# Gate products in column tiles, a first run of products of ones, and a last product in pieces, in a one-launch transformer layer

### What does this kernel compute?

```python
hn = rmsnorm(x, norm_mix)
proj = hn @ w_in                     # q, k | v | o | 8 gate columns (input, forget)
qk = silu(causal_dwconv(qk, conv_w)) # 4 taps
h = x + mlstm(q, k, v, o, gates) @ w_out          # 4 heads, 1024 positions, D = 1024
h = h + cross_attn(rmsnorm(h), rmsnorm(mem))      # 256 memory rows
h = h + (silu(rmsnorm(h) @ w_gate) * (rmsnorm(h) @ w_up)) @ w_down
out = rmsnorm(h, norm_final)
```

### What does the change do?

- The gate products take the raw float32 x and a gate weight already multiplied by the norm's gain. Row block k of a chunk goes to output partitions 32k to 32k+7 of the bank, so the four products of a chunk write four column tiles. `fold` now adds the four.
- TensorE begins with four float32 products of a tile of ones, 256 columns each, whose results are not used.
- ScalarE issues the four first key weight quarters on its own queue; the gain comes with the first x quarter, and the gate weights come later, in a transfer of their own. VectorE rounds the first key weight quarter. The rest part of the first x chunk goes to another buffer.
- The halo of the queries is 3 instead of 4 columns per tile (152 columns instead of 160).
- The last product of the feed-forward layer's second half runs as two of 256 columns, the second into a bank of its own; the last norm works on pieces of 512, 256 and 256 columns. ScalarE scales and stores the first half.
- Some convolution steps of VectorE and small gate steps of TensorE change their place in the order.

```diff
+            sp.dma_start(head[:, 0:KT + BANK], t["xt_head"]).then_inc(x_piece[0], 16)
+            for k in range(1, 4):
+                sp.dma_start(raw[0][:, k * BANK:(k + 1) * BANK], t["xt_first"][k - 1]).then_inc(x_piece[k], 16)
-            for k in range(4):
-                at_k = slice(k * BANK, (k + 1) * BANK)
-                sp.dma_start(raw[0][:, at_k], t["xt_first"][k]).then_inc(x_piece[k], 16)
-                if k == 0:
-                    sp.dma_start(front[:, :], t["front"]).then_inc(gw_loaded, 16)
-                sp.dma_start(wk_raw[:, 0, at_k], t["wk_first"][k]).then_inc(wk_loaded[k], 16)
             load(1)
             sp.dma_start(wk_raw[:, 1, :], t["wk"][0]).then_inc(wk_loaded[4], 16)
+            sp.dma_start(gate_w[:, :, :].rearrange("p k g -> p (k g)"), t["gate_w"]).then_inc(gw_loaded, 16)
...
+            for k in range(4):
+                sc.dma_start(wk_raw[:, 0, k * BANK:(k + 1) * BANK], t["wk_first"][k]).then_inc(wk_loaded[k], 16)
             for g in range(2):
                 for k in range(4):
                     x_split(g, k)
-                    wk_split(g, k)
+                    if (g, k) != (0, 0):
+                        wk_split(g, k)
...
-                dve.wait_ge(xt_sq, 4 * i + k + 1)
+                if i:
+                    dve.wait_ge(xt_sq, 4 * i + k + 1)
+                    dve.wait_ge(x_read, i)
...
-            def gate_rows(i, k):
-                h, lo = parts(AT["xt", i], 4)
-                kk = 4 * (i % 2) + k
-                mm(PS[:, Z_BANK, :], GW[:, kk, :], h[:, k, :], start=(kk == 0), stop=False)
-                return mm(PS[:, Z_BANK, :], GW[:, kk, :], lo[:, k, :], start=False, stop=(kk == KT - 1))
+            def gate_rows(i):
+                if i:
+                    raw_wait(pe, AT["xt", i])
+                x = whole(AT["xt", i], 4)
+                for k in range(4):
+                    ins = mm(PS[32 * k:32 * k + 2 * H, Z_BANK, :], GW[:, 4 * (i % 2) + k, :], x[:, k, :],
+                             start=(i % 2 == 0), stop=(i % 2 == 1))
+                return ins
...
-            pe.wait_ge(const_ready, 12)
-            pe.wait_ge(gw_ready, 1)
+            pe.wait_ge(const_ready, 1)
+            for half in (0, 1, 0, 1):
+                mm(PS[:, Z_BANK, half * BANK // 2:(half + 1) * BANK // 2], zrow[:, 0:P], zrow[:, 0:BANK // 2], start=True, stop=True)
...
                     pe.wait_ge(xt_hi, kk + 1)
-                    mm(PS[:, Z_BANK, :], GW[:, kk, :], xh[:, k, :], start=(kk == 0), stop=False)
...
                     pe.wait_ge(xt_lo, kk + 1)
-                    ins = mm(PS[:, Z_BANK, :], GW[:, kk, :], xl[:, k, :], start=False, stop=(kk == KT - 1))
...
                 if g == 0:
-                    ins.then_inc(chunk_used, 1)
+                    pe.wait_ge(gw_ready, 1)
+                    for k in range(4):
+                        pe.wait_ge(x_piece[k], 16)
+                    gate_rows(0).then_inc(chunk_used, 1)
+                    gate_rows(1).then_inc(x_read, 1)
+            pe.wait_ge(z_copied, 1)
+            gate_rows(2).then_inc(x_read, 1)
+            pe.wait_ge(const_ready, 11)
             sum_squares(0)
...
-            pe.wait_ge(z_copied, 1)
-            for g in range(2):
-                for k in range(4):
-                    pe.wait_ge(xt_lo, 8 + 4 * g + k + 1)
-                    ins = gate_rows(2 + g, k)
-            ins.then_inc(z_done, 1)
+                if i == 0:
+                    gate_rows(3).then_inc(x_read, 1)
...
-            down_product(z, 1)
+            for i, (piece, bank) in enumerate(zip(LAST_PIECES[1:], (DOWN_BANKS[:, 1, 0:BANK // 2], PS[:, GATE_FF[0], 0:BANK // 2]))):
+                ins = product(bank, [((ATH[:, ft + k, :], ATL[:, ft + k, :]), (h[:, k, piece], lo[:, k, piece])) for k in range(2)],
+                              i == 1, True)
+                ins.then_inc(chunk_used if i else down_half, 1)
```

More of the change, by code:

```diff
@@ L72, in build_block @@
     TAPS = 4
-    assert t["front"].shape[1] == KT * (1 + 2 * H) and t["rear"].shape[1] == 2 * H + TT + TAPS * 2 * H and 2 * H == TT
+    assert t["gate_w"].shape[1] == KT * 2 * H and t["rear"].shape[1] == 2 * H + TT + TAPS * 2 * H and 2 * H == TT
     F = t["gate"].shape[0] * CHUNK * P // D
@@ L77, in build_block @@
     HALO = 4
-    GQ = HALO + G
+    GQ = TAPS - 1 + G
     QW = TT * GQ
@@ L125, in build_block @@
         raw, rlo, rhi = [], [], []
+        head_at = take(4 * KT)
+        head = sb_at("head", [P, KT + CHUNK], head_at)
+        nmix = head[:, 0:KT]
         ring_at = [take(4 * CHUNK) for _ in range(NR)]
+        assert KT == 8 and ring_at[0] == head_at + 4 * KT
         area = take(32768 + 32832 + 32768 + 16640)
@@ L133, in build_block @@
         for i, at in enumerate(ring_at):
-            raw.append(sb_at(f"raw{i}", [P, CHUNK], at))
+            raw.append(sb_at(f"raw{i}", [P, CHUNK], at) if i else head[:, KT:KT + CHUNK])
             rlo.append(sb_at(f"rlo{i}", [P, CHUNK], at, F32R))
@@ L141, in build_block @@
         KF = sb_at("KF", [P, H, W], area)
-        GW = sb_at("GW", [P, KT, P], a1, F32R)
+        gate_w, GW = (sb_at(n, [P, KT, 2 * H], a1 + at) for n, at in (("gate_w", 0), ("GW", 1024)))
         sqsum = sb_at("sqsum", [P, 2, BANK], a1 + 4096)
@@ L188, in build_block @@
         mu16, m16 = sb("mu16", [R, G]), sb("m16", [R, G])
-        front, rear = sb("front", [P, KT * (1 + 2 * H)]), sb("rear", [P, 2 * H + TT + TAPS * 2 * H])
-        nmix, gate_w = front[:, 0:KT], front[:, KT:].rearrange("p (k g) -> p k g", k=KT)
+        rear = sb("rear", [P, 2 * H + TT + TAPS * 2 * H])
         gate_b, valid = rear[:, 0:2 * H], rear[:, 2 * H:2 * H + TT]
@@ L193, in build_block @@
         nmem, rbm = sb("nmem", [P, KT]), sb("rbm", [P, M])
+        GR = 3 * 32 + 2 * H
         fold = sb("fold", [P, 2 * H])
@@ L226, in build_block @@
         xt_hi, xt_sq, xt_lo = sem("xt_hi"), sem("xt_sq"), sem("xt_lo")
-        wk_hi, wk_lo = sem("wk_hi"), sem("wk_lo")
+        wk_first_hi, wk_hi, wk_lo = sem("wk_first_hi"), sem("wk_hi"), sem("wk_lo")
         gw_loaded, xo_loaded, cols_loaded, resid_loaded = (sem(n) for n in ("gw_loaded", "xo_loaded", "cols_loaded", "resid_loaded"))
         gain_loaded, mem_loaded, out_stored = sem("gain_loaded"), sem("mem_loaded"), sem("out_stored")
-        const_ready, gw_hi, gw_ready = sem("const_ready"), sem("gw_hi"), sem("gw_ready")
+        const_ready, gw_ready, x_read = sem("const_ready"), sem("gw_ready"), sem("x_read")
         xo_gained = sem("xo_gained")
@@ L308, in split_to @@
             return CHUNK * PAIRED // TT if PLAN[n][0] == "xn" else CHUNK
+        LO_SLOT = {AT["xt", 0]: SLOT[AT["xn", 1]]}
         def parts(n, k):
-            return [a[:, :].rearrange("p (k n) -> p k n", k=k) for a in (rhi[HSLOT[n]], rlo[SLOT[n]])]
+            return [a[:, :].rearrange("p (k n) -> p k n", k=k) for a in (rhi[HSLOT[n]], rlo[LO_SLOT.get(n, SLOT[n])])]
         def whole(n, k):
@@ L318, in q_in @@
         def q_in(h, j):
-            start = HALO - (TAPS - 1) + j
-            return qpre[:, h, :].rearrange("p (c t) -> p c t", t=GQ)[:, :, start:start + G]
+            return qpre[:, h, :].rearrange("p (c t) -> p c t", t=GQ)[:, :, j:j + G]
         def s_part(a, c):
@@ L343, in zt_wait @@
                 eng.wait_ge(zt_done, j // 2 + 1)
+        LAST_PIECES = slice(0, BANK), slice(BANK, 3 * BANK // 2), slice(3 * BANK // 2, D)
+        LAST_SUMS = hss[:, 2:3], hss[:, 3:4], hss[:, 0:1]
         def ff_width(b):
@@ L388, in _ @@
                 load(n)
[L389 to L392, removed]
+            sp.wait_ge(row_ready, 6)
+            sp.dma_start(out[:, BANK:], rowbuf[:, BANK:]).then_inc(out_stored, 16)
             sp.wait_ge(out_stored, 32)
@@ L397, in _ @@
             gp = nc.gpsimd
-            gp.memset(GW[:, :, :].bitcast(F32), 0.0).then_inc(const_ready, 1)
+            gp.memset(zrow[:, 0:BANK], 1.0).then_inc(const_ready, 1)
             gp.memset(ident[:, :], 0.0).then_inc(const_ready, 1)
@@ L413, in _ @@
             pool.wait_ge(const_ready, 11)
-            gp.tensor_tensor(fold[0:4 * H, :], ident[0:4 * H, 0:2 * H], ident[0:4 * H, 2 * H:4 * H], ALU.add).then_inc(const_ready, 1)
+            pick = lambda k: ident[0:GR, 32 * k:32 * k + 2 * H]
+            for k in range(1, 4):
+                gp.tensor_tensor(fold[0:GR, :], pick(0) if k == 1 else fold[0:GR, :], pick(k), ALU.add).then_inc(const_ready, 1)
+                pool.wait_ge(const_ready, 11 + k)
             for i, (dst, src) in enumerate(ROOTS):
@@ L455, in wk_split, with z_copy @@
                 sc.activation(WKH[:, g, at_k], wk_raw[:, g, at_k], ACT.Copy).then_inc(wk_hi, 1)
-            act.wait_ge(gw_loaded, 16)
-            act.wait_ge(const_ready, 1)
-            sc.activation(GW[:, :, 0:2 * H], gate_w[:, :, :], ACT.Copy).then_inc(gw_hi, 1)
+            def z_copy(half):
+                act.wait_ge(x_read, 1 + 2 * half)
```

(111 more changed lines are left out.)

7 lines of the change are left out of this document (4 added, 3 removed).

### Where does the old version spend its time?

How to read it: one execution, slowest core, us unless ns; L and a number is a source line. 1 busy time by engine, 2 the same in 40 slices (tenths; PEclk the granted TensorE clock), 3 DMA queues, 4 the chain that set the end, 5 groups by cost and what they waited for, 6 DMA issues and landing times.

```text
span 332.7 us, 4266 instructions; the slowest of 8 cores (330.9 to 332.7 us)
## 1 busy us (share of the span) xinstructions
PE 319.2 (96%) x1697; PEld 267.8 (80%) x1697; DVE 242.8 (73%) x279; ACT 199.7 (60%) x247; POOL 17.8 (5%) x27
## 2 busy tenths in 40 slices
PE   1999999999999999999999999999999999999992
PEld 1788998866579979999889888888888888888981
DVE  2766585985685597878598936638997979797973
ACT  3772636218947665655458728467859495858542
POOL 3000101000001501100000000000300000000000
PEclk9999999999999999999999999999999999999998
DMA  5999992005508599999699991669999999999301
GB/s 149 344 326 313 340 339 109 1 2 188 190 0 231 205 282 315 339 340 321 251 303 322 290 300 49 246 182 292 337 339 353 335 346 341 337 348 335 124 0 63
DMA packets 13124, 81.74 MB, mean 246 GB/s; under 512 B 1840, under 2 KB 1840, under 8 KB 3888
## 3 DMA queue, kind: packets, MB, share of 16 engines
q1 hardware_dynamic: 13104, 81.47, 73.6%
HBM read 80.94 MB, written 0.52 MB: 245 GB/s over the span
## 4 chain that ended last, share of the span: by engine, by line
PE 63%; issue 27%; DVE 5%; DMA 2%; ACT 1%; POOL 1%; SPq 0%; POOLq 0%; DVEq 0%; ACTq 0%
PE PS L1075 12%; PE PS L1076 12%; PE PS L1077 12%; PE PS L1083 9%; PE PS L1130 3%; PE PS L1136 2%; PE PS L1139 2%; PE PS L1263 2%; PE PS L1308 2%; DMA wk_raw<-wk_first 2%; DVE kconv L740 1%; DVE rlo L687 1%; PE PS L1394 1%; POOL cols L422 1%; PE PS L1132 1%
## 5 line engine op out<-in xcount | busy, mean ns | idle before, releaser
L687 DVE TENSOR_TENSOR rlo<-raw,rhi 128x2048 fp32r<-128x2048 f32 (+1 forms) x60 | 132.7, 2238 | 16.6 <-ACT rhi L436 16.1
L436 ACT ACTIVATE rhi<-raw 128x2048 fp32r<-128x2048 f32 (+1 forms) x61 | 113.0, 1876 | 13.1 <-PE PS L1077 13.1
L1075 PE MATMUL PS<-rhi,THL 128*128 128x512 f32 (+1 forms) x144 | 55.4, 384 | 0.0
L1076 PE MATMUL PS<-rlo,THL 128*128 128x512 f32 (+1 forms) x144 | 54.7, 380 | 0.0
L1077 PE MATMUL PS<-rhi,THL 128*128 128x512 f32 (+1 forms) x144 | 54.5, 378 | 0.0
L1077 PEld LDWEIGHTS PS<-rhi,THL 128*128 128x128 f32 x144 | 27.1, 188 | 5.4
L1075 PEld LDWEIGHTS PS<-rhi,THL 128*128 128x128 f32 x144 | 27.1, 188 | 5.0
L1076 PEld LDWEIGHTS PS<-rlo,THL 128*128 128x128 f32 x144 | 27.1, 188 | 4.8
L422 POOL TENSOR_TENSOR cols<-cols 128x2 f32<-128x2 f32 (+2 forms) x8 | 9.5, 1187 | 258.0 <-DVE cols L707 258.0
L740 DVE SCALAR_TENSOR_TENSOR kconv<-kpre,rear,kconv 128x512 f32<-128x512 f32 x24 | 17.8, 751 | 6.1 <-ACT kconv L480 5.5
L697 DVE SCALAR_TENSOR_TENSOR rlo<-raw,front,rhi 128x512 fp32r<-128x512 f32 x16 | 11.9, 752 | 10.6 <-ACT squares L450 10.6
(11 more groups left out here) (222 smaller groups left out, 609.8 us busy)
## 6 DMA issues: line engine op xcount, KB each, us to landing
raw<-gate SPq DMA_DIRECT2D x11, 1024.0 KB, 18.3
raw<-up SPq DMA_DIRECT2D x11, 1024.0 KB, 18.4
raw<-down SPq DMA_DIRECT2D x11, 1024.0 KB, 19.9
raw<-xn SPq DMA_DIRECT2D x4, 1024.0 KB, 15.6
raw<-wog SPq DMA_DIRECT2D x4, 1024.0 KB, 10.2
raw<-wv SPq DMA_DIRECT2D x4, 1024.0 KB, 12.2
raw<-mk SPq DMA_DIRECT2D x4, 1024.0 KB, 16.3
raw<-wout SPq DMA_DIRECT2D x4, 1024.0 KB, 9.4
```

The costliest lines, as they stand in the source:

```text
L436: sc.activation(rhi[HSLOT[m]][:, 0:split_to(m)], raw[SLOT[m]][:, 0:split_to(m)], ACT.Copy).then_inc(hi_ready, 1)
L687: v.tensor_tensor(rlo[SLOT[m]][:, 0:split_to(m)], raw[SLOT[m]][:, 0:split_to(m)], rhi[HSLOT[m]][:, 0:split_to(m)].bitcast(F32), ALU.subtra ...
L1075: mm(dst, wh, xh, start=first and k == 0, stop=False)
L1076: mm(dst, wh, xl, start=False, stop=False)
```

### How long did it take before?

| | |
|---|---|
| three runs | 355.99, 356.07, 334.56 us |
| profiled execution: its own time, span of the slowest core | 334.41 us, 332.7 us |
| TensorE busy | 319.2 us (96%) x1697 |
| VectorE busy | 242.8 us (73%) x279 |
| ScalarE busy | 199.7 us (60%) x247 |
| DMA | 81.74 MB, mean 246 GB/s |

### What was predicted before the run?

TensorE was taken as the bound, except for a data wait and slow products at the start. Gains of 2.3, 2.6, 3.8 and 0.4 sum to 9.1: 334.5 - 9.1 + 1.5 - 0.5 = 326.4 us, range 324.0 to 331.5.

### Did it help?

New time over old: 0.990, so faster.

The changed kernel took 331.68 us in the profiled execution, 330.91 and 331.96 us in two others, against 334.56 and 335.29 us of the kernel before: a ratio of 0.990, 95% interval 0.9885 to 0.9914. That is 3.3 us less, where 8.1 were forecast. Executions in which some cores were granted a TensorE clock near 0.91 instead of 0.99 are left out of these numbers.

The account below looks back on a forecast made before the run.

Parts of the forecast that it names:

- The first key product at 5.2 us, 2.3 us gained: Start: key quarter on ScalarE's queue, small front transfer gone; first key product at 5.2 us instead of 7.46, 2.3 us gained.
- The products of ones take away the slow start, 2.6 us: First twelve key products: products of ones fill the time before them, so the slow start of 2.6 us should fall there.
- Gate products in column tiles, 3.6 us for four rounds instead of 7.4: Gate products: 32 (7.4 us) become sixteen float32 ones, four column tiles side by side, 3.6 us; net 3.8 us gained.
- The strongest way in which the forecast was to fail: Column tiles run one after another: sixteen gate products cost 14.3 us instead of 3.6, giving about 337 us.
- 1.5 us taken off for TensorE catching up: Faster TensorE wants second key weights about their arrival at 18.80 us; gate products hold back VectorE's rest parts: 1.5 us lost.
- Everything between shifts along: Between the start and the end: all bound by TensorE, so it moves earlier with no further gain or loss.
- About 0.5 us at the end: After the last product: only half a bank left to add and square, where a whole bank's add took 0.69; saves 0.5 us.

### Why was the prediction wrong?

The prediction was 326.4 us, in a range of 324.0 to 331.5, with "faster by over 2%" most likely; the kernel took 331.68, just above the range, and won 1.0%. The direction was right, the size was not: 3.3 us were won of 8.1. The main cause: with the key weight quarters on a queue of their own beside the x quarters, the first x quarter landed late on one core of each pair 0/1, 2/3, 4/5, 6/7 (used at 5.5 to 6.8 us there, at 4.0 to 4.7 on the other four), and the slowest core, which sets the time and is one of the late ones, won 0.07 us in the first 36 us where the prediction had 4.4.

By stretches, on the slowest core of each kernel (before, after, won; all us):

| stretch | before | after | won | forecast |
|---|---|---|---|---|
| to the first query product | 36.63 | 36.56 | 0.07 | 4.4 |
| queries and gates, to the keys of the second half | 12.94 | 9.86 | 3.08 | 3.2 |
| from there to the output gate products | 28.64 | 29.29 | -0.65 | 0 |
| to the end of the last product | 248.35 | 248.34 | 0.01 | 0 |
| the end | 6.14 | 5.85 | 0.29 | 0.5 |

On the slowest core the first line adds up like this, won against forecast: 0.6 of 2.3 us by the earlier first key product (6.85 us against 7.46), 0.8 of 2.6 in the twelve slow products that follow, 0.9 of 1.0 by the gate products, -1.5 of -1.5 in waits for data (here for the second x quarter, used at 11.04 us), and -0.7 where nothing was forecast, in products that took longer just after that wait and after the gate rounds. Core 3, 329.8 us long, had no such wait; it was late at the start (7.59 us) and slow after it.

The second queue is not all of what was missing. With the key weight quarters back on one queue, the two cores of the one pair at full clock began the queries at 33.7 us, the slowest core of the changed kernel beside it at 36.4: 2.7 of the 4.3 us missing in this line. Among the rest are waits of 0.9 and 1.4 us for the gate weights, which now come later in the queue, and first products still slow (1.8 and 2.0 us for four). For the whole kernel I estimate about 2 us from the cores at full clock, so with this step right the forecast would still have been some 3 us too low.

- "The first key product at 5.2 us, 2.3 us gained." This is the step that failed. Four cores began at 4.8 to 5.6 us, but the others at 6.3 to 7.6, and the slowest at 6.85. The price that the prediction took for two queues was none: it saw a quarter third in its queue and took its place in the order as the cost, while a second queue's bytes move in the time of the first queue's. On the slow core some 0.78 MB had moved by 6 us, 0.34 of them from the key weights' queue, when its first 260 KB were complete. With these quarters alone put back on SyncE's queue, the first x quarter was used by 4.6 us on all 16 cores of two executions and the first key products began at 4.7 to 5.9 us; with these quarters alone moved to ScalarE's queue in the kernel before, the first x quarter was used as late as 7.4 us, the first key products began at 6.6 to 9.2 us where they had begun at 6.3 to 7.7, and the kernel became no faster (358.89 us at the median of its four lowest against 357.62). So undoing this part takes the lateness away, and doing it alone brings it. The Trainium skill, page "DMA: Bandwidth & Descriptors", section "Issuing engines are not separate DMA queues", says that transfers started by different engines run on the same DMA engines and interleave; the trace agrees: between 3 and 4 us on the slow core each of the two queues took 48% of the 16 engines' time. That just one core of each pair is late fits what the Trainium skill, page "HBM Reference", section "Specifications (TRN2)", says, that two cores share a memory domain's bandwidth; why that falls on one of the two no run here shows.
- "The products of ones take away the slow start, 2.6 us." Only on some cores. On the best core the first four key products took 1.20 us instead of 2.08; on the slowest, which stood idle for 1.7 us after the last product of ones, 2.04, and its first twelve won 0.8 us. Without the products of ones the kernel took 331.8 and 331.6 us beside 331.6 and 330.5 with them, too little to tell from none. This term hung in part on the step above: on four late cores the granted clock fell to 0.50 right after the wait. But on some cores the first products were slow without a wait, too (2.07 us for four); why is open.
- "Gate products in column tiles, 3.6 us for four rounds instead of 7.4." Right: a round took 0.91 to 0.98 us with 0.89 forecast, and the stretch that has the query products won 3.08 us. The strongest way in which the forecast was to fail, tiles one after another, did not come. The Trainium skill, page "TensorEngine Tiling (Array Packing)", section "Key Properties", says that tiles work independently, in parallel; the trace agrees, with 0.91 to 0.98 us for four. In the first stretch three rounds (2.8 us) stand for 16 gate products (3.7 us); on the slowest core these 0.9 us went into the waits and slower products named above.
- "1.5 us taken off for TensorE catching up." The size was right, by luck: TensorE was to want the second key weights too early, but on the slowest core it waited 1.5 us for the second x quarter instead, on core 3 for nothing behind the first quarter, and on the early cores 0.4 to 0.8 us at a time for the second x quarter or the gate weights. With three quarters of the first chunks filled instead of loaded, three of the late cores began the queries at 35.4 to 36.2 us again, with no wait behind the first quarter's: what they lacked was the first quarter.
- "Everything between shifts along." Not quite: 0.65 us went back. TensorE waited 1.3 us for VectorE's scan in the gate chain, where it had waited 0.4, and did so on all eight cores, early and late, so this belongs to the new order of the work and not to the start. The gate rounds read the raw x that VectorE then overwrites, and VectorE waited 3.25 and 1.97 us for them (it had waited 3.18 for ScalarE at the first of these places); some of its convolution steps moved, too. Which of these makes the 0.65 us no kernel tried; it is read from the trace. Behind it, 248.34 us against 248.35 bear the step out.
- "About 0.5 us at the end." It was 0.29.

### What carries over to other kernels?

A second queue added little bandwidth at the start: in the first 6 us the mean core moved 148 and 155 GB/s in two executions with two queues and 139 and 144 in two with one. So what is needed first should go first in one queue; a key weight quarter on a queue of its own beside the x quarters made the first key products later on the latest core (7.6 us) than it is with one queue (5.9). With eight cores read every core's trace, for the time is that of the slowest, and a gain on four of them is none. Products that only warm up TensorE are worth something only on the core that sets the time; here leaving them out did not move it (331.8 and 331.6 us without, 331.6 and 330.5 with).

### What did the runs show of the hardware that had not been expected?

- In the two executions of the changed kernel, in the one without the products of ones and in the one with the filled quarters, the first x quarter was late on exactly one core of each pair 0/1, 2/3, 4/5, 6/7: cores 1, 3, 4, 7; then 1, 2, 5, 7; 1, 2, 4, 7; 1, 3, 5, 6. Which of the two it is changes; the two cores of a pair lie 1.0 to 2.8 us apart. The late core also moved fewer bytes: in the first 6 us the late cores of these four traces averaged 108 to 147 GB/s, their partners 165 to 197. With one queue all 16 cores of two traces lay between 126 and 164, and none was late. Why the pair is so uneven is open.
- The slow start is in the granted clock only in part. On most cores it read 1.00 throughout, while key products of 512 columns followed each other 0.43 us apart (1.91 us for four overlapping ones), the lower of TensorE's two levels, 1.2 GHz; later 0.23 us apart, 2.4 GHz. But on four late cores the reading falls to 0.50 just there. On core 7 of the first trace of the changed kernel, which had stood idle for 2.11 us after the products of ones, the first four products took 1.46 us and the next four 1.91 (window, busy us and instructions of TensorE, granted clock, DMA share, GB/s):

```profile
6.00:7.00 1.00, 0.14 (x1) 1.00 0.86 281
7.00:8.00 1.00, 1.00 (x4) 0.81 1.16 289
8.00:10.00 2.00, 2.00 (x6) 0.50 1.00 302
```

So there the products of ones had raised the level, and it fell again after the wait. After 3.78 us of products of ones and an idle time of 2.3 us another late core was at the lower level for more than 5 us, with a reading of 1.00 throughout.
- Four float32 products of 512 columns in four column tiles took 0.91 to 0.98 us in all, about the time of one (0.89 us, estimated from the query products).
